# Modulation split over two stages, sub-keys turned ahead of time, and V taken in groups of eight blocks in a decoder block with product-key experts

**Profile.** The page is one execution under the profiler, slowest core; times in us unless marked ns, Lnnn a source line. Parts: engine busy times, 40 slices in busy tenths (PEclk is TensorE's granted clock), DMA queues, the critical chain, the costliest instruction groups (busy, mean ns, idle before and its releaser), DMA issues. The chain is left out here.

```text
span 3278.7 us, 47985 instructions
## 1 busy us (share of the span) xinstructions
PE 3015.3 (92%) x16720; PEld 1685.6 (51%) x16720; DVE 2185.2 (67%) x4018; ACT 1201.4 (37%) x1614; POOL 1664.0 (51%) x992
## 2 busy tenths in 40 slices
PE   8587999889797999999899999976999999999998
PEld 3344556764344666666566666542444444444443
DVE  0423444436312779999788888656888888888888
ACT  1202222333212444344477777323333333333332
POOL 0310000002101246566465656767888889889883
PEclk9798999569898999999999999997999999999999
DMA  9313222211233467777599989978888888888884
GB/s 355 115 47 97 65 65 56 64 62 71 77 102 95 131 231 255 248 251 244 180 321 311 317 312 317 361 279 302 304 291 298 300 298 303 297 295 297 298 303 189
DMA packets 345496, 721.66 MB, mean 220 GB/s; under 512 B 31056, under 2 KB 177872, under 8 KB 339088
## 3 DMA queue, kind: packets, MB, share of 16 engines
q1 hardware_dynamic: 265840, 431.38, 37.7%
q0 software_dynamic: 79520, 288.53, 27.3%
HBM read 588.62 MB, written 131.20 MB: 220 GB/s over the span
## 5 line engine op out<-in xcount | busy, mean ns | idle before, releaser
L1423 PE MATMUL x_s<-h_hi,xu_hi 128*128 128x384 f16 x2048 | 671.3, 328 | 28.4 <-issue 22.1
L1424 PE MATMUL x_s<-h_lo,xu_hi 128*128 128x384 f16 x2048 | 671.2, 328 | 0.0
L1425 PE MATMUL x_s<-h_hi,xu_lo 128*128 128x384 f16 x2048 | 670.9, 328 | 0.0
L2009 PE MATMUL xo<-xv_hi,xa_hi 128*128 128x512 f16 x1536 | 460.4, 381 | 52.2 <-DVE xa_lo L2054 36.5
L2061 DVE SCALAR_TENSOR_TENSOR y_ffn<-gv_row,g_coef,y_ffn 128x1024 f32<-128x1024 f32 x256 | 484.5, 1893 | 16.9
L1606 POOL TENSOR_TENSOR xu_lo<-xu_scaled,xu_hi 128x1024 f16<-128x1024 f32 x128 | 307.6, 2403 | 366.2 <-ACT xu_scaled L1520 365.6
L2009 PE MATMUL xo<-xv_lo,xa_hi 128*128 128x512 f16 x1536 | 459.6, 381 | 0.0
L2009 PE MATMUL xo<-xv_hi,xa_lo 128*128 128x512 f16 x1536 | 459.5, 381 | 0.0
L1628 POOL DMA_INDIRECT g_row<-in_w_u,g_idx x256 | 358.3, 1400 | 124.2 <-DVE g_now L1678 57.1
L1678 DVE CUSTOM_DVE_ANT_0 g_row<-g_row,h_rows 128x1024 f32<-128x1024 f32 x256 | 345.8, 1381 | 62.3 <-DMA g_row<-in_w_u,g_idx 60.1
L1982 ACT ACTIVATE xa_hi<-xv_act 128x768 f16<-128x768 f32 x128 | 107.9, 843 | 633.6 <-POOL xv_act L1960 633.6
(11 more groups left out here) (247 smaller groups left out, 4498.9 us busy)
## 6 DMA issues: line engine op xcount, KB each, us to landing
xu_raw<-in_w_u_turned SPq DMA_DIRECT2D x128, 512.0 KB, 6.2
xv_raw<-in_w_v SPq DMA_DIRECT2D x128, 512.0 KB, 5.9
acts<-x_act SPq DMA_DIRECT2D x128, 384.0 KB, 5.2
gates<-x_arena SPq DMA_DIRECT2D x48, 1024.0 KB, 8.3
xv_gate<-gates SPq DMA_DIRECT2D x64, 768.0 KB, 7.8
xv_act<-acts SPq DMA_DIRECT2D x128, 384.0 KB, 7.5
w_ada_ring<-in_w_ada SPq DMA_DIRECT2D x12, 2048.0 KB, 9.9
wq_raw<-in_w_query SPq DMA_DIRECT2D x16, 512.0 KB, 4.0
```

Source lines behind the costliest of these rows:

```text
L1423: nc.tensor.matmul(score[s][half][:, :], u_hi[:, s, c, :], h_hi[:, c, cols], start=(c == 0), stop=False)
L1424: nc.tensor.matmul(score[s][half][:, :], u_hi[:, s, c, :], h_lo[:, c, cols], start=False, stop=False)
L1425: mm = nc.tensor.matmul(score[s][half][:, :], u_lo[:, s, c, :], h_hi[:, c, cols], start=False, stop=(c == KD - 1))
L2009: mm = nc.tensor.matmul(out[2 * (tile % 4) + half][:, :], a[:, par, b, rows], v[:, par, b, half * BANK:(half + 1) * BANK], start=first, st ...
```

**Timings so far.**

- median of 3: 3259.61 us (3258.55 to 3285.18)
- profiled execution: 3279.89 us, span 3278.7 us
- granted TensorE clock, mean: 0.946
- TensorE busy: 3015.3 us, 92%
- VectorE busy: 2185.2 us, 67%
- GpSimd busy: 1664.0 us, 51%
- ScalarE busy: 1201.4 us, 37%
- moved by DMA: 721.66 MB, mean 220 GB/s

**Reference program.**

```python
mod = jax.nn.silu(c) @ w_ada[l] + b_ada[l]                       # (1, 6 * 1024)
sh1, sc1, gt1, sh2, sc2, gt2 = [m[:, None, :] for m in jnp.split(mod, N_MOD, axis=-1)]
h = rmsnorm(x, g_pre_mix[l]) * (1 + sc1) + sh1
proj = h @ w_in[l]
...
x = x + gt1 * rmsnorm(y, g_post_mix[l])
h = rmsnorm(x, g_pre_ffn[l]) * (1 + sc2) + sh2
y = peer_ffn(h, w_query[l], sub_keys[l], w_u[l], w_v[l])
x = x + gt2 * rmsnorm(y, g_post_ffn[l])
```

```python
q = (hf @ w_query).reshape(T, PEER_HEADS, 2, PEER_HALF)
sc = jnp.einsum('thpd,hpkd->thpk', q, sub_keys)
...
u = jnp.take(w_u, ec, axis=0)
a = jax.nn.gelu(jnp.einsum('cd,ced->ce', hc, u)) * gc
vv = jnp.take(w_v, ec, axis=0)
return jnp.einsum('ce,ced->cd', a, vv)
```

**Patch.** Opening: `modulation` now computes only the first four slices (the shift and scale rows of the first norm), with a ring of four slices of weights, and takes x in four loads of two tiles. The other eight slices are computed inside `norm_and_turn`, four between the transposes and four behind them, and the gate rows and the second scale row are formed there. Sub-keys: the host passes them turned, the stage loads them as they are, and the sixteen transposes and two copies go. Outputs: groups of eight blocks of V instead of four (a turn of the loops is sixteen blocks), four slots for gathered rows instead of eight with two rows ahead instead of four; x takes the place of the split V's buffers together with new room, and is loaded in two halves once the last group but one is multiplied; the squares share a V buffer.

```diff
@@ -49,8 +49,9 @@
 GT = 2
 TD = T - GT * P
 GQ = GT * SLOTS
+W_ADA = 4
 GRING, GBATCH = 8, 16
-VRING = 8
+VRING = 4
 PIECE = 64
 N_PIECE = TD // PIECE
 EPS = 1e-6
...
@@ -121,141 +122,125 @@
         self.eng.sem_inc(self.waited, 1)
+def mod_slice(n):
+
+    return slice(n * BANK, (n + 1) * BANK)
+
+
 def modulation(nc, dram, kept):
-
-
-
-    SLICE = BANK
-    NS = N_MOD * D // SLICE
-    RING = 3
-    N_TURN = NS // RING
-    x, mod = kept["x"], kept["mod"]
+    FIRST = 2 * D // BANK
+    x, mod, w, w_in, c_wide, gains = (kept[n] for n in ("x", "mod", "w_ada", "w_ada_in", "c_wide", "gains"))
     with ExitStack() as ctx:
         sb, ps, sem = ctx_tools(nc, ctx)
         c_raw = sb("c_raw", [P, KD])
         c_silu = sb("c_silu", [P, KD])
-        c_wide = sb("c_wide", [P, KD, P])
-        w = sb("w_ada_ring", [P, RING, KD, SLICE])
-        gains = sb("gains", [P, 4, D])
         squares = sb("m_squares", [P, D])
         sums, var, root, tmp = (sb(f"m_{n}", [P, TT]) for n in ("sum", "var", "root", "tmp"))
         inv = kept["x_inv"]
-        out = [ps(f"mod_ps{i}", [P, BANK]) for i in range(RING)]
-        c_in, gains_in, const_in = (sem(f"m_{n}") for n in ("cin", "gin", "kin"))
+        out = [ps(f"mod_ps{i}", [P, BANK]) for i in range(FIRST)]
+        c_in, gain_in, const_in = (sem(f"m_{n}") for n in ("cin", "gin", "kin"))
+        x_in = [sem(f"m_x_in{i}") for i in range(FIRST)]
         silu_done, wide_done = sem("m_silu"), sem("m_wide")
-        w_in = [sem(f"m_w_in{i}") for i in range(RING)]
-        slice_made, slice_kept, rows, gate_rows = (sem(f"m_{n}") for n in ("made", "kept", "rows", "gates"))
+        slice_made, slice_kept, rows = (sem(f"m_{n}") for n in ("made", "kept", "rows"))
         squared, var_made, root_made, steps = (sem(f"m_{n}") for n in ("sq", "var", "root", "step"))
         block = ctx.enter_context(nc.Block())
-
         w_view = dram["w_ada"][0].rearrange("(p k) n -> p k n", k=KD)
-
-        X_TURN = TT // N_TURN
-        loads = [3 if n < X_TURN else 2 for n in range(RING)]
+        PER = TT // FIRST
         @block.sync
         def _(sp):
+            def load(n):
+                sp.dma_start(w[:, n % W_ADA], w_view[:, :, mod_slice(n)]).then_inc(w_in[n % W_ADA], 16)
+                sp.dma_start(mod[:, mod_slice(n)], dram["b_ada"][0:1, mod_slice(n)].broadcast_to([P, BANK])) \
+                    .then_inc(w_in[n % W_ADA], 16)
+
             sp.dma_start(c_raw[:, :], dram["c"].rearrange("b (p k) -> (b p) k", k=KD)).then_inc(c_in, 16)
-
-            def turn(it):
-                for n in range(RING):
-
-                    behind(sp, slice_made, (it - 1) * RING + n + 1)
-                    col = bass.ds((it * RING + n) * SLICE, SLICE)
-                    sp.dma_start(w[:, n], w_view[:, :, col]).then_inc(w_in[n], 16)
-                    sp.dma_start(mod[:, col], dram["b_ada"][0:1, col].broadcast_to([P, SLICE])).then_inc(w_in[n], 16)
-                    if n < X_TURN:
-                        sp.dma_start(x[:, bass.ds(it * X_TURN + n, 1), :].rearrange("p a d -> p (a d)"),
-                                     dram["x"][0][bass.ds((it * X_TURN + n) * P, P), :]).then_inc(w_in[n], 16)
-
-            turns(sp, N_TURN, turn)
-            for i, name in enumerate(("g_pre_mix", "g_post_mix", "g_pre_ffn", "g_post_ffn")):
-                sp.dma_start(gains[:, i, :], dram[name][0:1, :].broadcast_to([P, D])).then_inc(gains_in, 16)
+            for n in range(FIRST):
+                load(n)
+                sp.dma_start(x[:, n * PER:(n + 1) * PER, :],
+                             dram["x"][0][n * PER * P:(n + 1) * PER * P, :].rearrange("(b p) d -> p b d", p=P)) \
+                    .then_inc(x_in[n], 16)
+            names = ("g_pre_mix", "g_post_mix", "g_pre_ffn", "g_post_ffn")
+            sp.dma_start(gains[:, 0, :], dram[names[0]][0:1, :].broadcast_to([P, D])).then_inc(gain_in, 16)
             for name in ("ident", "iota", "causal"):
                 sp.dma_start(kept[name][:, :], dram[name]).then_inc(const_in, 16)
+            for n in range(FIRST, FIRST + W_ADA):
+                sp.wait_ge(slice_made, n - W_ADA + 1)
+                load(n)
+            for i in range(1, 4):
+                sp.dma_start(gains[:, i, :], dram[names[i]][0:1, :].broadcast_to([P, D])).then_inc(kept["gains_in"], 16)
             sp.wait_ge(const_in, 48)
         @block.scalar
         def _(act):
             act.wait_ge(c_in, 16)
             nc.scalar.activation(c_silu[:, :], c_raw[:, :], ACT.Silu).then_inc(silu_done, 1)
-            for it in range(N_TURN):
-                for n in range(X_TURN):
-                    t = it * X_TURN + n
-
-                    act.wait_ge(slice_made, it * RING + n + 1)
-                    behind(act, squared, t)
-                    nc.scalar.activation(squares[:, :], x[:, t, :], ACT.Square,
-                                         accum_out=sums[:, t:t + 1]).then_inc(squared, 1)
+            for t in range(TT):
+                act.wait_ge(x_in[t // PER], 16)
+                behind(act, squared, t)
+                nc.scalar.activation(squares[:, :], x[:, t, :], ACT.Square, accum_out=sums[:, t:t + 1]).then_inc(squared, 1)
             act.wait_ge(var_made, 1)
             nc.scalar.activation(root[:, :], var[:, :], ACT.Sqrt).then_inc(root_made, 1)
         @block.tensor
         def _(pe):
             pe.wait_ge(wide_done, 1)
-
-            def turn(it):
-                for n in range(RING):
-                    pe.wait_ge(w_in[n], it * (16 * loads[n]) + 16 * loads[n])
-
-                    behind(pe, slice_kept, (it - 1) * RING + n + 1)
-                    for k in range(KD):
-                        mm = nc.tensor.matmul(out[n][:, :], c_wide[:, k, :], w[:, n, k, :],
-                                              start=(k == 0), stop=(k == KD - 1))
-                    mm.then_inc(slice_made, 1)
-
-            turns(pe, N_TURN, turn)
+            for n in range(FIRST):
+                pe.wait_ge(w_in[n], 32)
+                for k in range(KD):
+                    mm = nc.tensor.matmul(out[n][:, :], c_wide[:, k, :], w[:, n, k, :],
+                                          start=(k == 0), stop=(k == KD - 1))
+                mm.then_inc(slice_made, 1)
         @block.vector
         def _(dve):
             dve.wait_ge(silu_done, 1)
             nc.vector.tensor_copy(c_wide[:, :, :], c_silu[:, :, None].broadcast_to([P, KD, P])) \
                 .then_inc(wide_done, 1)
-            with dve.Fori(0, N_TURN) as it:
-                for n in range(RING):
-                    dve.wait_ge(slice_made, it * RING + n + 1)
-                    col = bass.ds((it * RING + n) * SLICE, SLICE)
-                    nc.vector.tensor_tensor(mod[:, col], out[n][:, :], mod[:, col], ALU.add) \
-                        .then_inc(slice_kept, 1)
-            dve.wait_ge(slice_kept, NS)
-
-            dve.wait_ge(gains_in, 64)
-            for m, g in ((1, 0), (4, 2)):
-                row = mod[:, m * D:(m + 1) * D]
-                nc.vector.scalar_tensor_tensor(row, row, 1.0, gains[:, g, :], ALU.add, ALU.mult).then_inc(rows, 1)
             ch = Chain(dve, steps)
             dve.wait_ge(squared, TT)
             nc.vector.tensor_scalar(var[:, :], sums[:, :], 1.0 / D, EPS, ALU.mult, ALU.add).then_inc(var_made, 1)
             dve.wait_ge(root_made, 1)
+            dve.wait_ge(var_made, 1)
             ch.wait(nc.vector.reciprocal(inv[:, :], root[:, :]))
-            dve.wait_ge(var_made, 1)
-
             ch.wait(nc.vector.tensor_tensor(tmp[:, :], inv[:, :], inv[:, :], ALU.mult))
             ch.wait(nc.vector.tensor_tensor(tmp[:, :], tmp[:, :], var[:, :], ALU.mult))
             ch.wait(nc.vector.tensor_scalar(tmp[:, :], tmp[:, :], -0.5, 1.5, ALU.mult, ALU.add))
             ch.wait(nc.vector.tensor_tensor(inv[:, :], inv[:, :], tmp[:, :], ALU.mult))
-            dve.wait_ge(rows, 2)
-
-        @block.gpsimd
-        def _(pool):
-            pool.wait_ge(slice_kept, NS)
-            pool.wait_ge(gains_in, 64)
-            for m, g in ((2, 1), (5, 3)):
-                row = mod[:, m * D:(m + 1) * D]
-                nc.gpsimd.tensor_tensor(row, row, gains[:, g, :], ALU.mult).then_inc(gate_rows, 1)
-            pool.wait_ge(gate_rows, 2)
-
-
-def norm_and_turn(nc, kept, scale_row, shift_row, h_hi, h_lo):
+            for n in range(FIRST):
+                dve.wait_ge(slice_made, n + 1)
+                nc.vector.tensor_tensor(mod[:, mod_slice(n)], out[n][:, :], mod[:, mod_slice(n)], ALU.add) \
+                    .then_inc(slice_kept, 1)
+            dve.wait_ge(slice_kept, FIRST)
+            dve.wait_ge(gain_in, 16)
+            row = mod[:, D:2 * D]
+            nc.vector.scalar_tensor_tensor(row, row, 1.0, gains[:, 0, :], ALU.add, ALU.mult).then_inc(rows, 1)
+            dve.wait_ge(rows, 1)
+
+
+def norm_and_turn(nc, dram, kept, scale_row, shift_row, h_hi, h_lo):
     x, inv, ident = kept["x"], kept["x_inv"], kept["ident"]
```

(105 more changed lines are left out.)

**Estimate beforehand.** In the steady output stage GpSimd (7.81 us a block) and TensorE (7.66 us) were taken as both nearly full. Opening -6, keys -7 and outputs +26 summed to +13 us, so 3273 us, range 3248 to 3303 us.

**Effect.** Run time went up by 0.92%.

The kernel after took 3302.93 us in the median of nine (3263.11 to 3317.11), the kernel before 3264.79 us (3257.40 to 3285.18) beside it. The ratio is 1.0092 with a 95% interval of 1.0058 to 1.0125, so the change costs 30 us, somewhere between 19 and 41. The median fell on the upper edge of the predicted range (3303) and 30 us above the predicted 3273.

A forecast was written before the change was run, and what follows sets the result against it.

The forecast's parts named there:

- its largest term: Output stage: filling and emptying with groups of eight, less the gain at group starts, net +26 us.
- the late start of the second group: Output stage: TensorE begins the second group only once supplied whole, 62 us later than about 2280 us.
- filling: Output stage: second group starts 62 us later, with only 31 us more work done meanwhile; +31 us.
- the fewer starts of groups: Output stage: groups of eight win only the start of each group, roughly -5 us in all.
- The prediction's other view, from the end: End of output stage: GpSimd stops one group before TensorE, and a group is now 62 us instead of 31.
- The ring of four gathered rows with two ahead: Output stage: four slots still leave gathers landing before VectorE wants them; no time added.
- the strongest way to a slower kernel: Output stage: late rows hold VectorE, then GpSimd; 0.3 us a block, 38 us more; slower by over 1% had chance 0.12.
- The opening: Start to the first norm's stage end: four slices ahead instead of twelve, closing near 137 us instead of 143; about -6 us.
- the norm's start near 50 us: Opening: with only four slices ahead, the norm starts earlier, near 50 us by estimate.
- The eight other slices: Opening: eight slices at 7.1 us, 57 us, share TensorE with the transposes and must end before the next stage.
- The turned keys: Before the first scores: sixteen transposes (3.9 us) go and the load, awaited 13.4 us, has longer rows; about -7 us.

**Why the range held, and which steps of the prediction missed.**

The prediction was 3273 us, within 1% of the time then measured (3259.61 us), leaning slower, with a range of 3248 to 3303 us. The measured median was 3302.93 us against 3264.79 us beside it, ratio 1.0092 (1.0058 to 1.0125). The direction was right and so was the mechanism of its largest term; the size was not, and that the range held, by less than a tenth of a microsecond, was luck: no term of the prediction stood for the clock that moved the median.

**The main cause of the slower time is the output stage, by 20 us.** In every profiled execution with groups of eight blocks it lasted 1091.7 to 1092.8 us, in every one with groups of four and the old ring 1070.4 to 1072.1 us. With groups of four put back and all else of the change kept, it took 1074.7 us, 4.0 us of which VectorE waited for the late load of x. Executions that were not profiled agree: with the new output stage alone in the kernel before, the two groups into which the times fall lay 19.8 and 18.8 us higher than without it on the same chip.

TensorE takes the first group block by block as GpSimd makes them, one in 7.8 us, and may begin the second only when all its blocks are split. So it began the second group 133.7 us after the stage's start instead of 76.6. Its waits up to there grew from 40.0 to 65.0 us: 12.4 us for the second group's blocks, where it had not waited before, 6.0 us more for single blocks of the first group, and 6.6 us more for VectorE to free PSUM. The prediction named the late start of the second group and priced filling at +31 us and the fewer starts of groups at -5 us. The gain was right (the waits at those starts fell from 12.0 to 6.6 us). The filling was sized too high: it had the second group start 62 us later, and it started 57.1 us later, mostly because in the kernel before TensorE came to it only after waiting for VectorE, a wait that the prediction left out. The prediction's other view, from the end, also shows in the traces: after GpSimd's last block the stage took 78.8 us instead of 47.4.

**The ring of four gathered rows with two ahead** was said to leave the rows landing in time, and was also the strongest way to a slower kernel (3311 us). The rows landed in time: a block still took GpSimd 7.79 us against 7.81, and VectorE waited for no gathered row in the steady part of the stage.

**The opening, forecast at -6 us, gave about 1 to 2.** The step that failed was the norm's start near 50 us. The row it needs is ready at 50.3 us, but the norm starts at 61 us: VectorE sits idle for 10.67 us, while SyncE issues two more slices of weights with their biases and three gain rows until 60.5 us, and the stage's barrier waits for SyncE too. That reading rests on the times of one trace. The biases alone take SyncE 5.28 and 3.83 us. The eight other slices then cost TensorE 57.8 us, as forecast (57), and GpSimd still formed a gate row behind the last of them, for 3.4 us, which the forecast left out. The stage closed near 141 us, not 137. The projection's first matmul started at 148.3 us instead of 150.6; over all profiled executions of this study it was 147.7 to 149.1 us with the new opening (mean 148.4) and 148.4 to 150.6 us with the old (mean 149.3).

**The turned keys, forecast at -7 us, gave nothing that the stage's length shows.** The sixteen transposes went, but TensorE then waited 18.4 us for the queries' tile, loaded behind the keys and two blocks of w_u, where it had waited 13.4 us for the keys and 2.1 us for the queries. The first scores came 18.3 us after the last copy of the queries began instead of 20.5, and the whole stage lasted 1189.9 us instead of 1189.4. The step that failed was to take work off TensorE as time saved without asking which load lands last.

**Of the 38.1 us between the two medians, about 22 are the price of the change and about 16 come from a clock in a stage whose program the change does not touch.** The times of either kernel fall in two groups some 25 us apart (before: 3248.67 to 3261.36 and 3271.74 to 3291.24 us in one set of 31; after: 3266 to 3282 and 3297 to 3309 us in one set of ten); the groups of the kernel after lie 22 to 25 us above those of the kernel before measured beside it. In the measured nine the kernel after had one execution in its lower group and the kernel before five, so the one median lies in an upper group and the other in a lower one. Upper group against upper group, the medians are 3303.0 and 3280.7 us.

What sets the groups apart shows in the traces. In all six profiled executions of kernels without added matmuls the granted clock falls to its lower level (1.2 GHz) 1.5 us after the last matmul of the forgetting attention, in a stretch of 7.8 to 8.2 us without a matmul, and comes back at times that differ: after 48 us in one execution of the kernel after (span 3261.9 us) and after 133 us in another (3303.7 us). The Trainium skill, "TensorE: Matmul & The Clock Gate", part 1, says that the array is throttled by default and released by activity, and that the number of slow matmuls varies from run to run. The trace agrees with the second: 48 to 133 us at 1.2 GHz in one and the same program. With the first it agrees only in part: TensorE was busy all the time from 600 us on, and the lower level still held for 22 us more in the one execution and 108 us in the other; here the measurement decides. With TensorE kept at work over that border and through the sparse units behind it by matmuls that nobody reads, the clock stayed at 2.4 GHz through the stage, and the kernel after took 3248.35 us (3245.22 to 3252.95), in one group, instead of 3302.93. That shows the cause of its two groups.

**What stays open.** Whether the change itself makes the late return of the clock likelier: the kernel after had 5 of 19 executions in its lower group, the kernel before 28 of 66 (none of seven in one of its sets), the new outputs alone 6 of 10, the change with groups of four 4 of 10, the new opening and keys alone 5 of 10. These counts don't settle it. And with the added matmuls in both kernels the medians stood 8 to 10 us apart, not 20. The kernel before so filled spread over 19 us in one set of ten (3229.78 to 3248.45 us) and had two of four 11 to 14 us above the other two in another, and none of the slower ones was profiled; their mean granted clocks (0.958 to 0.964) explain that only in part. What made them slower is not known.

**What to carry to other kernels.**

When a pipeline hands over groups of blocks between engines that are nearly equally full, the size of the group is paid at the first handover and won only at the small wait at each later one: 25 us against 5 here. Before a load's follow-up work is taken away, look at which load lands last without it, and at what else a stage's barrier waits for. And where the times of one program fall in two groups, compare group with group and traces stage by stage: the shorter of the two traces here belonged to the slower kernel.

**What the runs showed of the hardware.**

- The granted clock stayed at 1.2 GHz for 48 to 133 us in one and the same stage of one program, the last 22 to 108 us of it while TensorE was busy all the time (40.00 of 40 us in the profile). The stage took 100.3 and 140.0 us, 40 us apart (spans 3261.9 and 3303.7 us).
- Matmuls without use (34 of 512 columns at a border that had 7.8 to 8.2 us without TensorE work, and 54 of 256 columns before and between the first units behind it) kept the clock at 2.4 GHz. The kernel before took 3238.36 us with them instead of 3272.01 on the same chip (ratio 0.9906, interval 0.9871 to 0.9942), the kernel after 3248.35 us.
- On SyncE the issue of a 512-column broadcast of the biases took 3.6 to 6.6 us in the first stage of the kernel after, from the second one on, behind a 2 MB load of weights whose own issue took 0.6 to 1.5 us; in its second stage, with the loads some 8 us apart, it took 0.65 to 0.67 us.
